# Order of loads and of the first copies in the samples' attention of a hybrid decoder step

### What does this kernel compute?

```python
ki_past = cache_kidx[page_table].reshape(DB, past, IDX_DIM)      # DB 8, past 2048, pages of 128 rows
...
_, idx = lax.top_k(sc, topk)                                     # 256 of 2056 keys per query
...
k_sel = jnp.where(is_new, take_rows(k, new_idx), cache_k[phys, off])
v_sel = jnp.where(is_new, take_rows(v, new_idx), cache_v[phys, off])
return gathered_attention(q, k_sel, v_sel, valid)                # 16 heads, 4 key heads of 64
```

### What does the change do?

On SyncE, the load of key group 4b + 5 is issued in front of the two value groups instead of behind them; at the end of the stage, chunks 1 to 3 of the prompt's output are loaded in front of the weight unit instead of behind it. On VectorE, the copy of the first key group stands in front of the making of the query blocks, and that of the second in front of the mask selectors; the three helper functions move up unchanged.

```diff
                 sp.dma_start(vnew[:, b % 2, :], vs_d[DS * b:DS * b + DS, :]).then_inc(vn_in[b % 2], 16)
+                if b + 1 < DB:
+                    load_k(4 * b + 5)
                 for grp in range(2, 4):
                     if b >= 1:
                         sp.wait_ge(s_done, 4 * (b - 1) + grp + 1)
                     load_pages(sp, vpg[:, grp, :, :], cache_v, b, grp, vg_in[grp])
                 if b + 1 < DB:
-                    load_k(4 * b + 5)
                     load_k(4 * b + 6)
+            sp.wait_ge(d_qk, DB)
+            for c in range(1, 4):
+                load_att(c)
             load_units(U_PA + 3, U_PA + 4)
-            sp.wait_ge(d_qk, DB)
-            for c in range(1, KC):
+            for c in range(4, KC):
                 load_att(c)
             barrier(sp, 4)
...
+            kt_lower(0)
             dve.memset(qblk[:, :, :, :], 0.0)
             dve.drain()
             dve.wait_ge(d_cst, 16 * 4)
...
                     dve.tensor_copy(qblk[rows, j, :, col:col + 32].rearrange("p b (g t) -> p b g t", t=DS),
                                     qs[rows, j, :, :].rearrange("p g (b t) -> p b g t", t=DS))
+            kt_lower(1)
             for b in range(DB):
                 dve.tensor_scalar(esel[:, b, :, :], delta[:, None, :].broadcast_to((TS, NH, DS)), bsel[:, b:b + 1],
                                   None, ALU.mult)
             dve.drain().then_inc(d_set, 1)
...
-            kt_lower(0)
-            kt_lower(1)
             for b in range(DB):
```

More of the change, by code:

```diff
@@ L1875, in _ @@
             barrier(dve, 3)
[L1878 to L1889, removed]
             def att_lo(c):
@@ L1910, in _ @@
             kt_lower(0)
+            dve.memset(qblk[:, :, :, :], 0.0)
+            dve.drain()
+            dve.wait_ge(d_cst, 16 * 4)
+            for j in range(2):
+                for n2 in range(2):
+                    rows, col = slice(HD * n2, HD * n2 + HD), 32 * (2 * j + n2)
+                    dve.tensor_copy(qblk[rows, j, :, col:col + 32].rearrange("p b (g t) -> p b g t", t=DS),
+                                    qs[rows, j, :, :].rearrange("p g (b t) -> p b g t", t=DS))
             kt_lower(1)
+            for b in range(DB):
+                dve.tensor_scalar(esel[:, b, :, :], delta[:, None, :].broadcast_to((TS, NH, DS)), bsel[:, b:b + 1],
+                                  None, ALU.mult)
+            dve.drain().then_inc(d_set, 1)
             for b in range(DB):
```

### What does the profiler show before the change?

How to read it: one execution, slowest core, us unless ns; L and a number is a source line. 1 busy time by engine, 2 the same in 40 slices (tenths; PEclk the granted TensorE clock), 3 DMA queues, 4 the chain that set the end, 5 groups by cost and what they waited for, 6 DMA issues and landing times.

```text
span 3001.0 us, 42303 instructions
## 1 busy us (share of the span) xinstructions
PE 2640.4 (88%) x15731; PEld 2270.3 (76%) x15731; DVE 1360.3 (45%) x2746; ACT 689.1 (23%) x1187; POOL 678.0 (23%) x515
## 2 busy tenths in 40 slices
PE   3968999988777888889969999596899999999996
PEld 3968889987666777767745464596899898989894
DVE  5047999993566764233333243522512223131316
ACT  2034121112234443122232231301221111111111
POOL 5211212220000100100010000031443333333343
PEclk9979999999899999999977696698999999999999
DMA  5142322224211101355442341432011111111101
GB/s 191 52 111 53 95 98 88 87 67 109 62 53 38 46 27 43 114 157 173 146 156 89 103 136 48 166 133 103 29 57 43 42 42 42 42 42 42 42 28 60
DMA packets 174266, 244.03 MB, mean 81 GB/s; under 512 B 44401, under 2 KB 150034, under 8 KB 164754
## 3 DMA queue, kind: packets, MB, share of 16 engines
q1 hardware_dynamic: 140498, 204.03, 21.2%
q10 hardware_dynamic: 33600, 37.80, 3.7%
HBM read 180.00 MB, written 59.08 MB: 80 GB/s over the span
## 4 chain that ended last, share of the span: by engine, by line
PE 59%; DVE 20%; issue 7%; ACT 4%; DMA 3%; DVEq 3%; SPq 2%; POOL 2%; ACTq 0%; POOLq 0%; PEldq 0%
DVE masks L1734 6%; PE ps L1251 4%; PE ps L1252 4%; PE ps L1253 4%; PE ps L1273 4%; PE ps L1272 4%; PE ps L1271 4%; DVE maskS L1734 3%; PE ps L865 2%; PE ps L866 2%; PE ps L867 2%; PE ps L787 2%; PE ps L788 2%; PE ps L789 2%; PE ps L1205 2%
## 5 line engine op out<-in xcount | busy, mean ns | idle before, releaser
L417 POOL TENSOR_TENSOR pool_go<-pool_go 128x1 f32<-128x1 f32 x73 | 15.9, 218 | 2083.9 <-PE ps L867 938.5
L2130 DVE TENSOR_TENSOR res<-res,ps 128x512 f32<-128x512 f32 (+1 forms) x270 | 184.8, 687 | 516.5 <-PE ps L1273 516.5
L422 POOL TENSOR_TENSOR w_lo<-raw,w_hi 128x512 fp32r<-128x512 f32 x292 | 378.0, 1327 | 10.5
L865 PE MATMUL ps<-xt_hi,w_hi 128*128 128x368 f32 x768 | 261.8, 341 | 5.7 <-ACT kT L1362 5.3
L1251 PE MATMUL ps<-xt_hi,w_hi 128*128 128x368 f32 x768 | 254.1, 331 | 3.8 <-SPq L374 3.8
L866 PE MATMUL ps<-xt_lo,w_hi 128*128 128x368 f32 x768 | 256.6, 334 | 0.0
L867 PE MATMUL ps<-xt_hi,w_lo 128*128 128x368 f32 x768 | 255.8, 333 | 0.0
L1252 PE MATMUL ps<-xt_lo,w_hi 128*128 128x368 f32 x768 | 254.4, 331 | 0.0
L1253 PE MATMUL ps<-xt_hi,w_lo 128*128 128x368 f32 x768 | 253.9, 331 | 0.0
L1271 PE MATMUL ps<-w_hi,a_hi 128*128 128x512 f32 (+1 forms) x576 | 227.0, 394 | 8.5 <-DVE res L2130 8.5
L1273 PE MATMUL ps<-w_lo,a_hi 128*128 128x512 f32 (+1 forms) x576 | 227.0, 394 | 0.0
(11 more groups left out here) (296 smaller groups left out, 6106.8 us busy)
## 6 DMA issues: line engine op xcount, KB each, us to landing
raw<-w_stream SPq DMA_DIRECT2D x73, 1024.0 KB, 5.0
kpg<-cache_k SPq DMA_DIRECT2D x128, 128.0 KB, 2.1
qT_d<-kT ACTq DMA_DIRECT2D x48, 184.0 KB, 1.9
gate_d<-kT ACTq DMA_DIRECT2D x48, 184.0 KB, 1.9
gst<-gate_d SPq DMA_DIRECT2D x16, 552.0 KB, 5.2
gvog_d<-kT ACTq DMA_DIRECT2D x64, 128.0 KB, 1.9
qraw<-qT_d SPq DMA_DIRECT2D x64, 128.0 KB, 2.9
vpg<-cache_v ACTq DMA_DIRECT2D x64, 128.0 KB, 2.7
```

The source lines that it names most:

```text
L422: last = pool.tensor_tensor(w_lo[:, s, part], raw[:, s, part], w_hi[:, s, part].bitcast(F32), ALU.subtract)
L865: pe.matmul(out, hi, xt_hi[:, k, cols], start=k == 0, stop=False)
```

### How fast was the old version?

| what | us |
|---|---|
| median of 3 runs (lowest, highest) | 2991.57 (2990.27, 2994.62) |
| profiled execution: its own time, its span | 3002.93, 3001.0 |
| TensorE busy over the span | 2640.4 (88%) |
| granted TensorE clock, mean over the span | 0.924 |
| stage of the samples' attention, from the trace | about 1257 to 1528 |
| TensorE busy from 1300 to 1500, granted clock | 193.59 of 200, 1.00 |
| TensorE busy from 1262 to 1300, granted clock | 27.80 of 38, 0.76 |
| TensorE busy from 1500 to 1540, granted clock | 19.04 of 40, 0.66 |
| in front of the last full group of values TensorE stands, until ScalarE's copy of the probabilities | 8.65 |
| VectorE's zeroing of the query blocks, four copies into them, eight mask selectors | 1.76, 1.19, 1.65 |

### What happened to the run time?

The edit saved 1.0% of the run time.

| | before | after |
|---|---|---|
| median, us | 2993.1 (2990.27 to 2996.63, 4 runs) | 2957.18 (2952.89 to 2974.46, 4 runs) |
| ratio | | 0.9897, 95% interval 0.9848 to 0.9945 |
| profiled execution, its span | 3002.93, 3001.0 | 2974.46, 2972.5 |

The account below looks back on a forecast made before the run. TensorE, 88% busy, was taken to bound the kernel, with stages ending at barriers. Terms of 9 + 2 - 1 + 10 = 20 us took 2991.6 to 2971.6 us, within 2965 to 2980.

Parts of the forecast that it names:

- the first one of the prediction: Samples' stage: TensorE is 88% busy and stages end at barriers, so closing its hole or moving the barrier moves the end.
- Group 5's pages in front of the values: First batch: TensorE's 7.22 us wait for key pages goes, and about 2 us of slow matmuls after it; 9 us gained.
- The same wait in later batches: Later batches: TensorE's small wait for key pages, 1.9 us in four times, goes; 2 us gained.
- The first copies: Stage start: query blocks finish about 2 us later, with SyncE's load of group 3 behind them; 1 us lost.
- Chunks in front of the weights: Stage end: four chunks, not seven, follow the weight load; barrier falls near 1518, next stage started at 1528.46; 10 us gained.
- The sum for the stage: Samples' stage: 9 + 2 - 1 + 10 = 20 us gained, so 2971.6 us.
- The strongest way to slower: Pages 3 us late in each of seven batches, end gives nothing: about 3004 us; slower by over 0.2% given 0.02.

### Why was the prediction right about the stage and wrong about the time?

The prediction put the change at 20 us, 2971.6 us in all, from four terms inside the samples' stage. Measured were 2957.18 us and, in a second measurement of the same program, 2967.13. That the second median lies within the range that was given (2965 to 2980) is luck: two of its runs are at 2957 to 2959 and two at 2975 to 2976, none near 2967. The main cause of the difference is that about 22 us are won or not won in the linear attention behind the stage, which the change doesn't touch: in a profiled execution at 2974.46 us that stage took 349.8 us, in another of the same program at 2959.04 us it took 328.9, and before it took 350.5. Between the traces of before and of that last execution (spans 3001.0 and 2957.1 us) lie 43.9 us: 17.6 in the samples' stage, 21.6 in the linear attention, 3.2 in front of both and 1.6 behind. The step that failed is the first one of the prediction, that what closes a hole or moves the barrier of this stage moves the end by as much: everything behind the barrier was taken to keep its length.

- **Group 5's pages in front of the values, 9 us.** Right. TensorE's 7.2 us wait became 0.45 us, and the matmuls behind it ran at full clock. From the first batch's exponential to the second's it took 28.5 us instead of 37.9; with only this load moved the stage got 10.4 us shorter.
- **The same wait in later batches, 2 us.** Wrong, zero. With only this load moved the batches kept their 28.5 us. The profile named the page load behind the small gaps, but with the pages issued over 6 us ahead the gap of 0.49 us stayed: TensorE starts 0.1 us after ScalarE has copied the group in front, a copy that stands behind the exponential.
- **The first copies, 1 us lost.** Right in size. With only the copies moved the stage was 1.1 us longer (2.4 up to its last exponential) and the kernel 1.0007 times the time of before (0.9997 to 1.0017). TensorE's 5.0 us wait for the first copy turned into 0.9 us plus 3.8 us for the query blocks and selectors, and SyncE's first load behind the selectors went out later (7.3 us behind the first key copy in the changed kernel, 4.7 before).
- **Chunks in front of the weights, 10 us.** Right. With only the chunks moved the stage was 10.9 us shorter, 9.3 of them behind the last exponential; from the weight load to the next stage it took 15.5 us instead of 25.8, and 14.9 in the whole change. SyncE held the chunks back while it waited for GpSimd's split. The Trainium skill, "DMA: Bandwidth & Descriptors", section "Anatomy of one DMA — SWDGE (gpsimd) path", says that a DMA's semaphore wait happens on the issuing sequencer before dispatch; the trace agrees, SyncE stood 19.3 us at the weight load of before and the first chunk behind it went out 0.4 us after it.
- **The sum for the stage, 20 us.** It was 17.6 us in both traces of the changed kernel (268.8 to 251.2). Cut at ScalarE's exponentials, the first of these traces differs from before by +1.0 us up to the first, -9.3 in the first batch, +0.5 over the six later ones and -9.9 behind the last; the second by +0.4, -9.3, +0.4 and -9.0. So the 2 us of the later batches are the term of the stage that was missing. In the executions in which the linear attention stays long the stage is the whole gain: the four of them (one judged by its trace, three by their times) lie at 2974 to 2980 us against medians of 2993 and 2996.
- **The strongest way to slower**, values and keys late because SyncE is nearly full: not seen, though the slack was used: SyncE stood 12.6 us in front of page loads until TensorE had freed their buffers in before and 1.2 us in the changed kernel. The six later batches took 0.5 us longer together, not 3 us each.

What the linear attention does: it runs four heads with the same 1320 matmuls. Before, TensorE's granted clock falls from 1.00 to 0.50 (2.4 to 1.2 GHz) for 51.2 us in heads one, two and four, with only the chunks' loads or only group 5's load moved in two heads only, 328.5 us in place of 350.5. Either part alone came with the whole 22 us (2963.6 and 2968.1 us against 2995.6), which is why the parts don't add up: 32 + 27.6 us singly and 28.5 to 36 together. In the kernel with only group 5's load moved, with a useless write added that delays the linear attention by 0.8 us, the fall in the second head was back in six of ten executions (2986 to 2991 us; the other four 2955 to 2963), to judge by their times and clocks; without the write it had been absent in all four, which is few runs to compare. One such execution began its linear attention at 1512.4 us and was long, another without the write at 1517.3 and was short. So neither the earlier start nor what was moved decides by itself.

What does go with the form, in all eight traces, is where the start of the linear attention falls between two changes of TensorE's clock. It starts at half clock each time. Where the clock came back to full 4.0 to 5.0 us after the first matmul, the stage was long (before, only the copies moved, one trace of the whole change, and group 5's load moved with a delay of 0.8 or 4.2 us: 4.2, 4.1, 4.0, 5.0 and 4.8 us); where it came back after 5.2 to 5.7 us, it was short (only group 5's load moved, only the chunks moved, the other trace of the whole change: 5.2, 5.7 and 5.7 us). The closest two, long and short (stretch, its length, busy time of each engine, then the granted clock, third from the end):

```profile
1512.40:1517.40 5.00, 5.00 (x16) 5.00 (x17) 1.73 (x6) 1.20 (x1) 0.00 (x0) 0.50 0.80 248
1517.40:1548.10 30.70, 27.27 (x156) 23.89 (x155) 14.78 (x23) 14.31 (x18) 3.85 (x4) 1.00 0.34 109
...
1517.30:1522.50 5.20, 5.20 (x17) 5.20 (x18) 1.73 (x6) 1.43 (x2) 0.00 (x0) 0.50 0.82 244
1522.50:1553.20 30.70, 27.25 (x156) 23.76 (x154) 14.78 (x23) 14.11 (x17) 3.98 (x4) 1.00 0.34 108
```

That a shift of tenths of a microsecond against the clock decides is thus the reading that fits all traces. It was read from them afterwards and no run set this moment itself: a longer delay (4.2 us, where 3.4 were meant, forecast to give the short form) gave the long one in eight of ten executions.

TensorE's work in front of the fall in the second head is no different: it is busy 9.92 of 10.2 us ahead of it, and 9.42 of 9.7 us in the same place of an execution in which the fall doesn't come. The Trainium skill, "TensorE: Matmul & The Clock Gate", section "Part 1: The HAM clock gate (the "warmup" mystery)", says that the array's clock is gated by how busy it has lately been, and that the watching runs free and isn't reset by a kernel's start. The runs agree in that one program gives both forms; that the watching runs free is the page's statement and none of these runs measured it.

What stays open: why before shows the long form in every run, to judge by its times (2989 to 3003 us), although its start, too, varies by some microseconds. The stretch in front of the samples' stage, also unchanged, differed by up to 10 us between the profiled executions (its end 1249.8 to 1259.7), 6.7 us of it between two of the same program. These are two of its stretches in the profile of before:

```profile
900.00:1000.00 100.00, 77.47 (x719) 67.54 (x719) 68.35 (x165) 44.39 (x98) 0.00 (x0) 0.97 0.13 35
...
1100.00:1200.00 100.00, 84.91 (x712) 76.35 (x709) 51.87 (x134) 34.94 (x69) 7.11 (x6) 0.93 0.12 35
```

and the same two in the profile of after, with a clock of 1.00 and 0.97:

```profile
900.00:1000.00 100.00, 75.99 (x718) 66.11 (x720) 71.88 (x174) 45.26 (x99) 0.00 (x0) 1.00 0.14 38
...
1100.00:1200.00 100.00, 85.75 (x717) 77.44 (x716) 48.38 (x135) 34.25 (x72) 7.11 (x6) 0.97 0.18 52
```

From 800 us to the first key copy the clock is at half for 41.0 us in before and for 24.7 in this execution of the changed kernel. It can't be the whole account: with 40 to 41 us at half clock the first key copy came anywhere from 1255.7 to 1259.7. What makes the rest of the 10 us was not tested.

### What carries over to other kernels?

Price a change by the stage that it touches, then look in the profile for stages behind it in which TensorE's clock falls and recovers: each such stretch can come or go from one execution to the next and with small shifts, here 22 us at a time, and the range of a forecast has to hold both. Judge such a change by the stage's own length in the trace, over several executions, and measure each part alone; parts that each give more than their stage shows share a common term. A small gap that the profile puts down to a load is worth checking against the end of the other engines' work, since a wait for several things is named after one of them.

### What did the runs show of the hardware?

- TensorE stayed at half clock for 51.2 us while it was busy for 50.27 of them, with small matmuls (64 to 256 columns, most on half of the array's rows or columns); the same work ran at full clock in the second head of other executions.
- The same program and data give two lengths of a stage, 329 or 350 us, with the same 1320 matmuls and the same busy time of VectorE (115.98 and 115.99 us) and ScalarE (93.64 and 93.54 us).
- In eight traces the linear attention took 350 us where TensorE's clock came back to full 4.0 to 5.0 us after its first matmul (five traces) and 329 us where it came back after 5.2 to 5.7 us (three).
- With one write of zeros of 0.69 us on VectorE in front of it, the linear attention took 22.5 us longer in the profiled execution of the kernel in which only group 5's load was moved; four of ten launches of that program stayed short by their times, so the write does not force the long form.
